# Eight-core RG-LRU and pooling trunk: the beginning of the program in another order, first weights by plain loads with casts

## The edit

- The first inputs and the norm weights are issued first; all small loads move from ScalarE's queue to SyncE's, among the first chunks.
- A chunk of `w_in` is loaded in f32 by a plain DMA from SyncE's queue into one of six staging tiles, and cast into the ring in turn by VectorE and ScalarE. The gate weights' room no longer holds chunks as such; it serves as staging.
- The preparation of the small weights is cut into four steps, each with its own position.
- `w_out` and `w_ple` come by casting DMAs from GpSimd's queue; their factor 0.5 moves into the residual add and the copy of `p`. `w_ple_gate` stays with staging and VectorE.
- The factor 32 of the norms moves into `rstd_ops`, so that the scalings of `G1BC` and `G3` go.
- All positions of the table are new.

```diff
-    for k in range(4):
-        load_x(k)
+    load_x(0)
+    load_x(1)
+    P.dma(lambda e: e.dma_start(out=G1BC.ap, in_=d_norm_mix[0].partition_broadcast(128)), ..., queue="act")
+    load_x(2)
+    load_x(3)
...
-    for src, r0, n in vec_rows:
-        P.dma(..., lane=vs.buf, writes=[vs.buf], queue="act")
+    def vec_loads():
+        for src, r0, n in vec_rows:
+            P.dma(..., lane=vs.buf, writes=[vs.buf])
...
-    def setup_tail():
+    def cv_setup():
...
+    def setup_sc():
...
+    def setup_wg():
...
+    def setup_wpool():
...
+    WST = [WPGST[0], WPGST[1], XR[0], WPGST[2], WPGST[3], XR[1]]
+    UST = [XR[2], TGC]
...
+    def out_load(u):
+        if u < 8:
+            P.dma(lambda e: e.dma_start(out=wout_v[:, u, :], in_=d_w_out[0][u * 128:(u + 1) * 128, :]), lane=WOUT.buf,
+                  writes=[WOUT.buf], queue="pool")
...
+    def chunk_load():
+        n = wst_at["loaded"]
+        if n >= NM or n >= wst_at["conv"] + len(WST):
+            return
+        stage = WST[n % len(WST)]
+        claim(stage, ("w", n))
+        m = order1[n]
+        P.dma(lambda e: e.dma_start(out=stage.ap.rearrange("p (k n) -> p k n", k=8),
+                                    in_=d_w_in[0][:, m * 128:(m + 1) * 128].rearrange("(k p) n -> p k n", p=128)),
+              lane=stage.buf, writes=[stage.buf])
+        wst_at["loaded"] += 1
...
     def pump():
...
-                P.dma(lambda e, slot=slot, m=m: e.dma_start(
-                    out=slot.ap.rearrange("p (k n) -> p k n", k=8),
-                    in_=d_w_in[0][:, m * 128:(m + 1) * 128].rearrange("(k p) n -> p k n", p=128)),
-                    lane=SWL[id(slot)], writes=[slot.buf], queue="pool")
+                eng = CONV_ENG[i % len(CONV_ENG)]      # ('dve', 'act')
+                if eng == "act":
+                    P.op("act", lambda e, stage=stage, slot=slot: e.activation(out=slot.ap, in_=stage.ap, func=AF.Copy),
+                         reads=[stage.buf], writes=[slot.buf])
+                else:
+                    P.op(eng, lambda e, stage=stage, slot=slot: e.tensor_copy(out=slot.ap, in_=stage.ap),
+                         reads=[stage.buf], writes=[slot.buf])
                 unsaved[key] = (slot, m)
+                wst_at["conv"] += 1
+                chunk_load()
...
-    at(-2.3, setup_tail)
+    at(OFF[3]["cv"], cv_setup)
+    at(OFF[3]["wg"], setup_wg)
+    at(OFF[3]["wp"], setup_wpool)
+    at(OFF[3]["sc"], setup_sc)
...
-    at(-2.89, lambda: load_x(4))
-    at(-2.2, pump)
+    at(-3.5, lambda: [chunk_load() for _ in range(2)])
+    at(-3.45, vec_loads)
+    at(-3.4, lambda: load_x(4))
+    at(-2.65, lambda: [chunk_load() for _ in range(2)])
+    at(-2.6, small_loads)
+    at(-2.55, lambda: [chunk_load() for _ in range(2)])
```

More of the change, by code:

```diff
@@ L190 @@
 HBA, HBI, CL, HCL, BPS = 0, 8, 16, 24, 32
[L191 to L204, removed]
@@ new lines @@
+OFF = {0: {'halo': -0.5181, 'copy': 0.0692, 'save': 0.5037, 'gl': 0.2321, 'conv': 0.2267, 'ml': 0.4127, 'tgl':
+       0.3227, 'tml': 0.5568, 'sml': 0.5672, 'gates': 1.3018, 'tri': 1.4364, 'exp': 2.3539, 'ti': 1.8588, 'min': 2.363,
+       'sqrt': 2.6897, 'scan': 2.6968, 'out': 2.909, 'xphalo': 0.8437, 'xp': 0.6177, 'xpcopy': 0.9996, 'win': 1.0438,
+       'pl': 1.4331, 'gp': 0.5503, 'mp': 0.6142, 'tgp': 0.7312, 'pg': 0.772, 'tmp': 0.7346, 'smp': 0.8497, 'spg': 0.902,
+       'add': 1.3085, 'atr': 0.3515, 'asq': -3.0558, 'asc': -0.0326, 'a2': 2.5878}, 1: {'halo': -0.4775, 'copy': 0.0154,
+       'save': 0.3236, 'gl': -0.0114, 'conv': 0.1845, 'ml': 0.3652, 'tgl': 0.182, 'tml': 0.4873, 'sml': 0.6445, 'gates':
+       1.1436, 'tri': 1.3166, 'exp': 1.3628, 'ti': 1.4321, 'min': 1.3631, 'sqrt': 1.7054, 'scan': 2.3585, 'out': 2.884,
+       'xphalo': 0.4847, 'xp': 0.523, 'xpcopy': 0.6192, 'win': 0.9568, 'pl': 1.5492, 'gp': 0.079, 'mp': 0.1842, 'tgp':
+       0.7099, 'pg': 0.5927, 'tmp': 0.7021, 'smp': 0.834, 'spg': 1.0959, 'add': 1.234, 'atr': 0.0673, 'asq': -3.1735,
+       'asc': -0.6006, 'a2': 1.5971}, 2: {'pb': 0.8045, 'o': 0.4266, 'cadd': 0.5533, 'cast': 0.7177, 'csq': 1.1901, 'crs':
+       1.3558, 't': 1.4893, 'tc': 1.5183, 'pgm': 1.9249, 'th': 2.0608, 'f': 2.0877, 'gate': 2.1022, 'res': 2.2918, 'ysq':
+       2.4484, 'yrs': 2.5609, 'fin': 3.038, 'store': 3.1169}, 3: {'cs': 64.2468, 'c0': 66.0097, 'csp': 0.6123, 'a1':
[3 rows of a table added]
@@ L347, in relbank @@
             fb_free.append(i)
-    wk_free = {"p": list(range(NWORK)), "s": list(range(NWORKS))}
+    wk_free = {"p": [], "s": list(range(NWORKS))}
     wk_min = {"p": NWORK, "s": NWORKS}
@@ L434, in load_x @@
               writes=[slot.buf])
-    for k in range(4):
-        load_x(k)
+    load_x(0)
+    load_x(1)
+    P.dma(lambda e: e.dma_start(out=G1BC.ap, in_=d_norm_mix[0].partition_broadcast(128)), lane=G1BC.buf,
+          writes=[G1BC.buf], queue="act")
+    load_x(2)
+    load_x(3)
     P.op("pool", lambda e: e.memset(NEGH.ap, -0.5), writes=[NEGH.buf])
@@ L446, in build_program @@
     vs = WORK[11]
-    P.dma(lambda e: e.dma_start(out=G1BC.ap, in_=d_norm_mix[0].partition_broadcast(128)), lane=G1BC.buf,
-          writes=[G1BC.buf], queue="act")
     P.op("pool", lambda e: e.memset(vs.ap[0:8, 0:128], 0.0), writes=[vs.buf])
@@ L453, in build_program @@
     ]
-    for src, r0, n in vec_rows:
[L455 to L463, removed]
+    def vec_loads():
+        for src, r0, n in vec_rows:
+            P.dma(lambda e, src=src, r0=r0, n=n: e.dma_start(out=vs.ap[r0:r0 + n, 0:128],
+                                                             in_=src.rearrange("(a b) -> a b", b=128)),
+                  lane=vs.buf, writes=[vs.buf])
+        P.dma(lambda e: e.dma_start(out=vs.ap[CW:CW + 32, 0:128],
+                                    in_=d_conv_w[0].rearrange("k (a b) -> (k a) b", b=128)),
+              lane=vs.buf, writes=[vs.buf])
+        P.dma(lambda e: e.dma_start(out=vs.ap[BP:BP + 8, 0:128],
+                                    in_=d_b_pool[0].rearrange("g (a b) -> (g a) b", b=128)),
+              lane=vs.buf, writes=[vs.buf])
     def wpair(i):
@@ L470, in build_program @@
         s_ap, s_b = wpair(n_)
-        sv = s_ap.rearrange("p (c n) -> p c n", c=8)
-        q = dsrc[0].rearrange("(c two) i j -> two i c j", two=2)
         P.op("pool", lambda e, s_ap=s_ap: e.memset(s_ap, 0.0), writes=s_b)
[L474 to L477, removed]
+        wg.append((s_ap, s_b, dst, dsrc[0].rearrange("(c two) i j -> two i c j", two=2)))
@@ L478, in build_program @@
     pa_ap, pa_b = wpair(2)
     pb_ap, pb_b = wpair(3)
[L480 to L483, removed]
     s1_ap, s1_b = wpair(4)
-    P.dma(lambda e: e.dma_start(out=s1_ap[0:12, :], in_=d_sconv), lane=s1_b[0], writes=s1_b, queue="act")
@@ L486, in build_program @@
-    P.dma(lambda e: e.dma_start(out=s1_ap[12:16, :], in_=d_slru), lane=s1_b[0], writes=s1_b, queue="act")
     s2 = WORK[10]
[L488 to L513, removed]
@@ L514, in build_program, with small_loads @@
-    P.op("dve", lambda e: e.reciprocal(out=INVC.ap, in_=INVC.ap), reads=[INVC.buf], writes=[INVC.buf])
-    P.op("dve", lambda e: e.tensor_scalar(out=G1BC.ap, in0=G1BC.ap, scalar1=32.0, scalar2=None, op0=ALU.mult),
-         reads=[G1BC.buf], writes=[G1BC.buf])
-    def setup_tail():
-        P.op("dve", lambda e: e.tensor_scalar(out=G3.ap, in0=G3.ap, scalar1=32.0, scalar2=None, op0=ALU.mult),
-             reads=[G3.buf], writes=[G3.buf])
+    def small_loads():
+        for s_ap, s_b, dst, q in wg:
+            sv = s_ap.rearrange("p (c n) -> p c n", c=8)
+            P.dma(lambda e, sv=sv, q=q: e.dma_start(out=sv[0:64, :, 0:64], in_=q[0]), lane=s_b[0], writes=s_b)
+            P.dma(lambda e, sv=sv, q=q: e.dma_start(out=sv[64:128, :, 64:128], in_=q[1]), lane=s_b[0], writes=s_b)
@@ new lines, in small_loads1, with small_loads2 @@
+    def small_loads1():
+        P.dma(lambda e: e.dma_start(out=pa_ap.rearrange("p (g j) -> p g j", g=4),
+                                    in_=d_w_pool[0].rearrange("g p j -> p g j")), lane=pa_b[0], writes=pa_b)
+        P.dma(lambda e: e.dma_start(out=pb_ap, in_=d_pool_scale[0].partition_broadcast(128)), lane=pb_b[0],
+              writes=pb_b)
+    def small_loads2():
+        P.dma(lambda e: e.dma_start(out=s1_ap[0:12, :], in_=d_sconv), lane=s1_b[0], writes=s1_b)
+        P.dma(lambda e: e.dma_start(out=s1_ap[12:16, :], in_=d_slru), lane=s1_b[0], writes=s1_b)
+        P.dma(lambda e: e.dma_start(out=s2.ap[0:60, 0:512], in_=d_spool), lane=s2.buf, writes=[s2.buf])
@@ new lines, in load_g3 @@
+    def load_g3():
+        P.dma(lambda e: e.dma_start(out=G3.ap, in_=d_final_norm.partition_broadcast(128)), lane=G3.buf,
+              writes=[G3.buf])
+    def cv_setup():
+        bk = newbank()
+        P.op("pe", lambda e: e.transpose(out=bk.ap[:, 0:96], in_=vs.ap[0:96, 0:128], identity=IDF.ap[0:96, 0:96]),
+             reads=[vs.buf, IDF.buf], writes=[bk.buf])
+        P.op("dve", lambda e: e.tensor_copy(out=CV.ap, in_=bk.ap[:, 0:96]), reads=[bk.buf], writes=[CV.buf])
```

(148 more changed lines are left out.)

## The program it belongs to

```python
u = rmsnorm(x, norm_mix)
xl, gl, xp, gp, ml, mp = split(u @ w_in)          # w_in: 1024 x 5632, f32 in HBM
xc = causal_conv(xl, conv_s, conv_w, conv_b)
h  = rg_lru(xc, ...)                              # gates by w_rg_a, w_rg_i; a scan over time
A  = h * silu(gl)
pg = einsum(multi_pool(xp, pool_s), w_pool) + b_pool
B  = pg * pool_scale * silu(gp)
x = x + (sigmoid(ml) * A + sigmoid(mp) * B) @ w_out
x = x + sigmoid(rmsnorm(x, norm_ple) @ w_ple_gate) * (p @ w_ple)
y = rmsnorm(x, final_norm)
```

## Where the time went without the edit

| what | value |
|---|---|
| time, median of 3 runs | 1120.14 us (1118.62 to 1122.42) |
| the profiled execution's own time | 1115.55 us |
| span of its slowest core | 1114.0 us (cores 1105.2 to 1114.0) |
| PE, DVE, ACT, POOL busy | 89%, 81%, 72%, 59% of the span |
| chain that ended last | PE 55%, DVE 17%, issue 9%, ACT 7%, POOL 5%, DMA 4% |
| DMA, mean over the span | 146 GB/s |

### One profiled run, no edit

One profiled execution on the slowest core, in us unless ns is written; L12 is line 12 of the kernel. 1 busy time (PEld: TensorE's weight loads), 2 busy tenths in 40 slices (PEclk: granted clock), 3 DMA queues, 4 the chain that ended last, 5 costly groups with the idle time before them and its releaser, 6 DMA issues.

```text
span 1114.0 us, 19325 instructions; the slowest of 8 cores (1105.2 to 1114.0 us)
## 1 busy us (share of the span) xinstructions
PE 994.3 (89%) x5185; PEld 471.9 (42%) x5185; DVE 906.5 (81%) x1250; ACT 796.8 (72%) x1294; POOL 656.3 (59%) x742
## 2 busy tenths in 40 slices
PE   0479897976999999999999999999999998999894
PEld 0234343332444444444444444454444454444341
DVE  2557889897579989999889999898888889888753
ACT  1567666666587778878788687878788776777653
POOL 1635666645437665566656766656666775666644
PEclk9999898997999999999999999999999999999997
DMA  7999997546355544455444444444454443444211
GB/s 197 127 250 179 171 182 133 133 156 199 91 179 157 166 158 124 146 166 169 133 141 149 140 145 151 149 154 156 119 157 147 138 129 95 151 150 135 83 50 76
DMA packets 115918, 162.34 MB, mean 146 GB/s; under 512 B 55577, under 2 KB 60953, under 8 KB 115813
## 3 DMA queue, kind: packets, MB, share of 16 engines
q1 hardware_dynamic: 66714, 146.72, 42.1%
q0 software_dynamic: 45760, 11.54, 11.5%
q10 hardware_dynamic: 3339, 2.86, 1.1%
HBM read 143.50 MB, written 29.12 MB: 155 GB/s over the span
## 4 chain that ended last, share of the span: by engine, by line
PE 55%; DVE 17%; issue 9%; ACT 7%; POOL 5%; DMA 4%; ACTq 2%; DVEq 0%; POOLq 0%; SPq 0%
PE psum L624 33%; PE psum L1207 8%; PE psum L1149 8%; DVE wk L768 5%; DMA wr<-w_in 3%; PE psum L1227 2%; DVE wk L1049 1%; ACT L1036 1%; DVE xrt L1250 1%; PE psum L1183 1%; DVE wk L869 1%; DVE wk L858 1%; DVE wk L834 1%; ACT wk L851 1%; ACT wk L846 1%
## 5 line engine op out<-in xcount | busy, mean ns | idle before, releaser
L624 PE MATMUL psum<-ut,wr 128*128 128x512 bf16 x2560 | 594.5, 384 | 17.4 <-DMA wr<-w_in 6.0
L624 PEld LDWEIGHTS psum<-ut,wr 128*128 128x128 bf16 x2560 | 249.4, 99 | 312.3 <-issue 36.3
L768 DVE SCALAR_TENSOR_TENSOR wk<-xlw,cvec,wk 128x512 f32<-128x512 f32 x192 | 215.4, 1122 | 21.1 <-POOL xlw L720 3.9
L633 POOL TENSOR_TENSOR stat<-stat,negh 128x1 f32<-128x1 f32 x99 | 80.1, 810 | 204.0 <-DVE stat L631 193.3
L1207 PE MATMUL psum<-wpg,u2t 128*128 128x512 bf16 x528 | 121.2, 383 | 10.3 <-ACT u2t L1195 8.7
L1149 PE MATMUL psum<-wout,mg 128*128 128x512 bf16 x512 | 119.4, 387 | 2.2 <-POOL mg L1065 2.2
L1243 POOL TENSOR_TENSOR xrt<-xrt 128x1024 f32<-128x1024 f32 x30 | 80.5, 2684 | 25.5 <-DVE xrt L1235 21.7
L879 POOL COPY hst<-wk 128x1 f32<-128x1 f32 x48 | 18.1, 377 | 128.1 <-DVE wk L869 127.7
L1170 ACT ACTIVATE junk<-xrt 128x1024 bf16<-128x1024 f32 x60 | 63.8, 1064 | 40.9 <-POOL xrt L1243 38.3
L1065 POOL TENSOR_TENSOR mg<-mg,wk 128x512 bf16<-128x512 bf16 x64 | 83.6, 1307 | 12.5 <-DVE wk L1055 12.2
L890 POOL TENSOR_TENSOR mg<-wk 128x512 bf16<-128x512 f32 x64 | 89.8, 1403 | 0.0
(11 more groups left out here) (161 smaller groups left out, 1822.3 us busy)
## 6 DMA issues: line engine op xcount, KB each, us to landing
wr<-win_bf SPq DMA_DIRECT2D x264, 256.0 KB, 3.0
xs<-xp SPq DMA_DIRECT2D x33, 512.0 KB, 4.2
xrt<-xp SPq DMA_DIRECT2D x29, 512.0 KB, 4.1
yp<-xrt SPq DMA_DIRECT2D x29, 512.0 KB, 3.0
wr<-w_in POOLq DMA_DIRECT2D x28, 256.0 KB, 15.1
win_bf<-wr SPq DMA_DIRECT2D x28, 256.0 KB, 8.5
wpg<-w_in POOLq DMA_DIRECT2D x16, 256.0 KB, 21.9
xrt<-w_out SPq DMA_DIRECT2D x8, 512.0 KB, 12.0
```

Of the source, the lines that this page charges most:

```text
L624: P.op("pe", lambda e, kc=kc: e.matmul(bank.ap[:, col:col + N], lhsT=wv[:, kc, :], rhs=ut_v[:, kc, :], start=(kc == 0), stop=(kc == 7)), r ...
L633: P.op("pool", lambda e: e.tensor_tensor(out=st.ap[:, 1:2], in0=st.ap[:, 2:3], in1=NEGH.ap, op=ALU.pow), reads=[st.buf, NEGH.buf], writes= ...
L768: P.op("dve", lambda e, j=j, k=k: e.scalar_tensor_tensor(out=acc_v, in0=xlw_v[:, :, 3 - j:3 - j + L], scalar=CV.ap[:, CW + k * 8 + c:CW + ...
```

## A guess before measuring

It took the late first projection, waiting on inputs and w_in chunks, to set the end. Terms: -22 (start) + 4 (VectorE) - 2 (GpSimd), about -20 us, so 1100 us, with 1086 to 1113 us 8 times in 10.

## Measured

New time over old: 0.9974, so close to no change.

The changed kernel takes 1118.63 us (median of 20 runs), the kernel before 1120.56 us; the ratio is 0.9974 (95% interval 0.9962 to 0.9986), about 3 us less. Some executions of either kernel ran slower at a lower clock on one half of the chip; the medians are over all 20, the ratio leaves those out. The profiled execution took 1117.64 us, with cores from 1101.1 to 1116.0 us. L656 is now the projection matmul, L693 the square, L704 the scaling of a normalization, L714 its transposes, L627 and L630 the casts of a chunk on ScalarE and VectorE, L606 the load of a chunk.

A forecast was written before the change was run, and what follows sets the result against it.

The forecast's parts named there:

- The start: Beginning of the kernel: first square at about 11 us, first projection at about 26 us instead of 48.34.
- should wait in staging by then: Chunks of w_in, requested beside the inputs, were to be in staging when the first projection starts at about 26 us.
- The step that failed: From the first projection to the end: all 22 us saved lie on the path that sets the end.
- the 22 us that were to be saved: First projection: the term of -22 us, for starting at about 26 us instead of 48.34.
- The rival named in it: DMA saturated behind the start: early start only waits for chunks, 8 us of VectorE paid, about 1128 us; slower had 0.08.
- The price of the casts: 44 casts on VectorE and ScalarE: VectorE gains some 8 us net, of which 4 us were counted as lost.
- 2 us for GpSimd: GpSimd relieved of 44 issues of about 0.94 us each, counted as 2 us saved.
- the 23 us on ScalarE: Half of the 44 casts on ScalarE, at about 1.04 us each: 23 us of added work.

## Afterwards

### Why the prediction was wrong

The prediction was 1100 us with 1086 to 1113; the measured 1118.63 us lie outside, in the direction that was forecast.

*The start.* It held that inputs and chunks requested first would let the first projection begin at about 26 us instead of 48.34. It began at 21.67 us on the slowest core; the mean of the cores went from 47.2 to 22.6 us. This step was right, and its size somewhat under the measured one. Of the chunks that "should wait in staging by then", though, only two had been asked for before 19 us (slowest core; see the last point of this section).

*The step that failed:* that all of it lies on the path that sets the end, "since everything behind it follows in order". The first projection does not set the pace: the work becomes steady only when the inputs of both tiles worked side by side are transposed, and the last of these transposes came at 53.9 us, before at 53.4. The main cause is the new casts' place in the order of VectorE and ScalarE. Up to seven chunks ahead of use, a cast stands in front of normalizations and of copies out of PSUM whose data are there, and while its chunk has not landed, the engine waits: 6.01 and 4.09 us on VectorE ahead of the last scaling of a normalization, for which TensorE then stood 13.65 us, and 7.53 and 4.76 us on ScalarE. Before, the cast was part of the DMA, and a chunk that had not landed held up, of the engines that compute, TensorE alone, by 6.0 us on the slowest core. That is the last figure of this line of its page (matmuls with chunks in the ring; busy us, mean ns, idle us before them and what ended most of it):

```profile
L624 PE MATMUL psum<-ut,wr 128*128 128x512 bf16 x2560 | 594.5, 384 | 17.4 <-DMA wr<-w_in 6.0
```

With the casts held to three chunks ahead for the first 16 chunks, and nothing else changed, the first scan (the recurrence over time, a step on VectorE behind the first projections) came at 69.9 instead of 83.3 us and the ratio to the kernel before was 0.9863 (0.9826 to 0.9901) instead of 0.9974 (0.9962 to 0.9986). These are about 15 us less than before (1.4% of 1115 us), but not 15 us of the head start: at the first scan the kernel with this limit is 7.2 us ahead of the kernel before (69.9 against 77.1) and at the 16th, the last of the two tiles, 6.0 us (253.7 against 259.7). So of the 22 us that were to be saved, the order of the casts cost 13.4 at the first scan, and with it mended about 7 arrive there. The rest of the 15 us comes later; the new positions act there, but what brings it was not run apart.

The Trainium skill, in "PSUM — Partial Sum Buffer", section "Engine vs sequencer instructions", says that the queues of ScalarE, VectorE and GpSimd are strict FIFO. The trace agrees: VectorE was idle for 6.01 and 4.09 us with a scaling behind the casts whose input tile had been squared at 28.06 us.

*The rival named in it,* that the DMA is saturated and the early start only waits for chunks, at 1128 us, came nearer than the forecast (9 us off, not 19), and is right that chunks were awaited: with half the bytes of the first 12 chunks left out the ratio was 0.9824. But the chunks awaited were not those that TensorE needed. With all the bytes and casts three ahead almost the same was gained (0.9863), at 273 GB/s between 40 and 60 us against 276 in the changed kernel. That moving the casts behind the last normalization alone gave only 0.9946 is the same mechanism one step on: TensorE ran 15 us earlier up to the 65th matmul and then stood 17.63 us, because a convolution stood behind the cast of the eleventh chunk.

*The price of the casts* was counted by their busy time, 4 us net on VectorE, less 2 us for GpSimd; the 23 us on ScalarE stood at nothing, without a reason. In the changed kernel no price shows: from the first to the 16th scan, where both tiles are worked, the kernel took 182.6 us before (259.7 - 77.1) and 182.0 after (265.3 - 83.3). But the positions are new there too. With the positions of before and the new beginning the same stretch took 186.6 us (272.3 - 85.7), 4.0 more than before. That would fit the 4 us that were counted; how much of it the casts cost was not measured apart.

*Left out:* that all positions of the table are new; the sum has no term for them. With the positions of all tiles' steps as before, and the rest of the change kept, the kernel took 1.0085 (1.0064 to 1.0106) of the time before. So the rest of the change by itself cost some 9 us instead of saving 20, and the positions are worth about 12 us to the changed kernel, 10 of them (340.7 - 330.8) up to the 17th scan, the first of the next tile. The measured 3 us are what is left of the two. How they would divide the other way round is open: neither the new positions on the old beginning nor the old positions with casts three ahead were tried.

*Open:* with casts three ahead PE still stands 12.1 us for scalings between 20 and 90 us (21.7 in the changed kernel, slowest core each). How much of that the bytes set was not tried apart; half chunks with the casts moved brought the first scan to 66.3 us. Nor was the order of SyncE's queue tried, which now issues chunks and small loads one behind the other (changed kernel):

```profile
8.04 4.87 SPq L459 DMA_DIRECT2D wk<-norm_ple  x1
...
19.32 0.44 SPq L606 DMA_DIRECT2D xrt<-w_in  x1
...
22.44 5.40 SPq L485 DMA_DIRECT2D wk<-w_rg_a  x1
...
32.27 0.86 SPq L606 DMA_DIRECT2D wpg<-w_in  x1
```

The third chunk is asked for only at 19.32 us and the fifth at 32.27 us, behind small loads whose issues took up to 5.40 us each. SyncE's issues make up 6% of the chain that ended last, and 0% before. Whether chunks asked for ahead of the small loads would have landed sooner is not shown.
